# Two heads of a 64-wide attention at a time on TensorE, their products issued in turn

### What is the reference?

```python
def chunk_attention(q, k, v, rel_bias):          # cut; 256 tokens are 4 chunks, all within the band
    scores = jnp.einsum('bcqhd,bckhd->bhcqk', qc, kb).astype(jnp.float32) * (hd ** -0.5)
    ...
    scores = scores + bias[None, :, None, :, :]
    scores = jnp.where(valid[None, None, :, None, :], scores, NEG_INF)
    p = jax.nn.softmax(scores, axis=-1).astype(v.dtype)
    out = jnp.einsum('bhcqk,bckhd->bcqhd', p, vb)
```

### What was edited?

The step of one head becomes the step of a pair of heads, c = 0 to 7. A pair starts every three tiles, so both orders end within the same tiles. In a pair's score step the four products go in the order upper rows, lower rows, upper rows, lower rows of the array, the odd head into the bank `SB`; in the value step they alternate between the two column halves. The odd head's transposes go into `TB`, so the first pair's transposes now wait for the semaphore `std` at 3, which ACT raises when it has read `TB` for the norm. All semaphore counts follow.

```diff
-        for hd in range(A_HEADS):
-            steps += [(t + d, -hd, name, hd) for d, name in enumerate(("h2_bias", "h2_score", "h2_exp", "h2_prob", "h2_flip", "h2_val"))]
-            t += 1 + hd % 2
+        for c in range(A_HEADS // 2):
+            steps += [(t + 3 * c + d, c, name) for d, name in enumerate(("h2_bias", "h2_score", "h2_exp", "h2_prob", "h2_flip", "h2_val"))]
...
-            def h2_score(hd):
+            def h2_score(c):
...
-                e.matmul(SA[:, 0:T], q2[kk, ch, P:T], k2[kk, ch, :], start=True, stop=True)
-                e.matmul(SA[:, T:T + P], q2[kk, ch, 0:P], k2[kk, ch, 0:P], start=True, stop=True).then_inc(S["h2_score"], 1)
+                for kk, bank in ((upper, SA), (lower, SB)):
+                    e.matmul(bank[:, 0:T], q2[kk, c, P:T], k2[kk, c, :], start=True, stop=True)
+                for kk, bank in ((upper, SA), (lower, SB)):
+                    e.matmul(bank[:, T:T + P], q2[kk, c, 0:P], k2[kk, c, 0:P], start=True, stop=True).then_inc(S["h2_score"], 1)
...
+            def h2_flip(c):
+                if c:
+                    e.wait_ge(S["h2_pt"], 2 * c)
                 else:
                     e.wait_ge(S["turned_lo"], 2 * KD)
+                    e.wait_ge(S["std"], 3)
+                for b, bank in enumerate((TA, TB)):
+                    s = s2[b]
+                    e.wait_ge(S["h2_prob"], 4 * c + 2 * b + 2)
+                    e.transpose(bank[:, 0:P], s[:, 256:384], ident)
...
-                e.matmul(OB[r:r + 64, 0:T], v2[:, 0, c], pt[:, 0:T], start=True, stop=False, skip_group_check=True)
-                e.matmul(OB[r:r + 64, P:T], v2[:, 1, c], pt[:, T:], start=False, stop=True, skip_group_check=True).then_inc(S["h2_val"], 1)
+                for b, rows_ in enumerate((upper, lower)):
+                    e.matmul(OB[rows_, 0:T], v2[:, 0, own[b]], pt2[b][:, 0:T], start=True, stop=False, skip_group_check=True)
+                for b, rows_ in enumerate((upper, lower)):
+                    m = e.matmul(OB[rows_, P:T], v2[:, 1, own[b]], pt2[b][:, T:], start=False, stop=True, skip_group_check=True)
+                m.then_inc(S["h2_val"], 1)
...
-            def h2_mask(hd):
+            def h2_mask(c):
...
+                for b, bank in enumerate((SA, SB)):
+                    e.wait_ge(S["h2_score"], 2 * c + b + 1)
+                    e.wait_ge(S["h2_bias"], 2 * c + b + 1)
+                    e.scalar_tensor_tensor(s2[b], bank[:, 0:T + P], A_DIM ** -0.5, bias[b], ALU.mult, ALU.add).then_inc(S["h2_mask"], 1)
+                for b in range(2):
+                    e.wait_ge(S["h2_mask"], 6 * c + 1 + b)
+                    e.tensor_reduce(mx[b][:, 0:1], s2[b][:, 0:T], AX.X, ALU.max)
+                    e.tensor_reduce(mx[b][:, 1:2], s2[b][:, T:T + P], AX.X, ALU.max).then_inc(S["h2_mask"], 1)
...
-                e.copy(q2[r:r + 64, ch, :], OB[r:r + 64, 0:T]).then_inc(S["h2_out"], 1)
+                e.copy(q2[:, c, :], OB[:, 0:T]).then_inc(S["h2_out"], 1)
```

More of the change, by code:

```diff
@@ L452, in two_blocks @@
         steps = []
-        for hd in range(A_HEADS):
-            steps += [(t + d, -hd, name, hd) for d, name in enumerate(("h2_bias", "h2_score", "h2_exp", "h2_prob", "h2_flip", "h2_val"))]
-            t += 1 + hd % 2
-        for t, _, name, hd in sorted(steps, key=lambda x: (x[0], -x[1])):
-            place(min(t, FIRST["qm", 0] - 1), name, hd)
+        for c in range(A_HEADS // 2):
+            steps += [(t + 3 * c + d, c, name) for d, name in enumerate(("h2_bias", "h2_score", "h2_exp", "h2_prob", "h2_flip", "h2_val"))]
+        for t, c, name in sorted(steps):
+            place(min(t, FIRST["qm", 0] - 1), name, c)
         for n in range(12):
@@ L790, in hn_col @@
                 e.wait_ge(S["tn_sum"], 4)
+                e.wait_ge(S["h2_pt"], A_HEADS)
                 e.wait_ge(S["std"], 3)
@@ L804, in cv_col2 @@
                 e.matmul(TB[:, 0:T], ones, sumsq, start=True, stop=True).then_inc(S["norm_col"], 1)
-            def h2_score(hd):
-                ch, r = hd // 2, 64 * (hd % 2)
-                kk = slice(r, r + 64)
+            upper, lower = slice(0, 64), slice(64, P)
+            def h2_score(c):
                 e.wait_ge(S["qkv2"], 4)
                 e.wait_ge(S["qkv2"], 8)
-                if hd:
-                    e.wait_ge(S["h2_mask"], 3 * hd - 2)
+                if c:
+                    e.wait_ge(S["h2_mask"], 6 * c - 2)
@@ L823, in h2_flip @@
+                for kk, bank in ((upper, SA), (lower, SB)):
+                    e.matmul(bank[:, T:T + P], q2[kk, c, 0:P], k2[kk, c, 0:P], start=True, stop=True).then_inc(S["h2_score"], 1)
+            def h2_flip(c):
+                if c:
+                    e.wait_ge(S["h2_pt"], 2 * c)
                 else:
                     e.wait_ge(S["turned_lo"], 2 * KD)
-                e.transpose(TA[:, 0:P], s[:, 256:384], ident)
-                e.transpose(TA[:, P:2 * P], s[:, 0:P], ident)
-                e.transpose(TA[:, 2 * P:3 * P], s[:, P:T], ident).then_inc(S["h2_flip"], 1)
@@ L829, in h2_val @@
-            def h2_val(hd):
-                r, pt = 64 * (hd % 2), pt2[hd % 2]
-                c = slice(hd * A_DIM, (hd + 1) * A_DIM)
+                    e.wait_ge(S["std"], 3)
[3 more added lines that the diff above has]
+                    e.transpose(bank[:, 0:P], s[:, 256:384], ident)
+                    e.transpose(bank[:, P:2 * P], s[:, 0:P], ident)
+                    e.transpose(bank[:, 2 * P:3 * P], s[:, P:T], ident).then_inc(S["h2_flip"], 1)
@@ L832, in h2_val @@
+            def h2_val(c):
+                own = [slice(hd * A_DIM, (hd + 1) * A_DIM) for hd in (2 * c, 2 * c + 1)]
                 e.wait_ge(S["qkv2"], 12)
-                e.wait_ge(S["h2_pt"], hd + 1)
-                if hd:
-                    e.wait_ge(S["h2_out"], hd)
+                e.wait_ge(S["h2_pt"], 2 * c + 2)
+                if c:
+                    e.wait_ge(S["h2_out"], c)
                 else:
                     e.wait_ge(S["turned_lo"], 2 * KD)
-                e.matmul(OB[r:r + 64, 0:T], v2[:, 0, c], pt[:, 0:T], start=True, stop=False, skip_group_check=True)
@@ L870, in hm_val @@
                     e.wait_ge(S["mkv"], 8)
-                    e.wait_ge(S["h2_out"], A_HEADS)
+                    e.wait_ge(S["h2_out"], A_HEADS // 2)
                 for i in range(2):
@@ L1030, in qm_out @@
                 if u == 0:
-                    e.wait_ge(S["h2_val"], A_HEADS)
+                    e.wait_ge(S["h2_val"], A_HEADS // 2)
                 e.copy(pair(qm, u), z).then_inc(S["qm"], 1)
@@ L1276, in cv_silu2, with h2_exp, h2_pt, h2_out @@
                 yc_hi(3)
[L1278 to L1292, removed]
-                e.copy(q2[r:r + 64, ch, :], OB[r:r + 64, 0:T]).then_inc(S["h2_out"], 1)
+            def h2_exp(c):
+                for b in range(2):
+                    s, st = s2[b], stats[:, 16 * b:16 * b + 16]
+                    e.wait_ge(S["h2_mask"], 6 * c + 5 + b)
+                    e.activation(s[:, 0:T], s[:, 0:T], ACT.Exp, bias=st[:, 0:1], accum_out=st[:, 2:3])
+                    e.activation(s[:, T:T + P], s[:, T:T + P], ACT.Exp, bias=st[:, 1:2], accum_out=st[:, 3:4]).then_inc(S["h2_exp"], 1)
+            def h2_pt(c):
+                if c:
+                    e.wait_ge(S["h2_val"], c)
+                for b, bank in enumerate((TA, TB)):
+                    e.wait_ge(S["h2_flip"], 2 * c + b + 1)
+                    e.copy(pt2[b], bank[:, 0:T + P]).then_inc(S["h2_pt"], 1)
+            def h2_out(c):
+                e.wait_ge(S["h2_val"], c + 1)
+                e.copy(q2[:, c, :], OB[:, 0:T]).then_inc(S["h2_out"], 1)
             def ao_hi(c):
-                e.wait_ge(S["h2_out"], 4 * c + 4)
+                e.wait_ge(S["h2_out"], 2 * c + 2)
                 if c == 0:
@@ L1311, in hm_pt @@
                 e.wait_ge(S["hm_flip"], m + 1)
-                e.wait_ge(S["hm_val"], m) if m else e.wait_ge(S["h2_val"], A_HEADS)
+                e.wait_ge(S["hm_val"], m) if m else e.wait_ge(S["h2_val"], A_HEADS // 2)
                 e.copy(pt_mem, TA[:, :]).then_inc(S["hm_pt"], 1)
@@ L1826, in cv_silu2 @@
                 yc_lo(3)
-            def h2_mask(hd):
[L1829 to L1834, removed]
+            def h2_mask(c):
+                mx = [stats[:, 16 * b:16 * b + 2] for b in range(2)]
+                if c:
+                    e.wait_ge(S["h2_flip"], 2 * c)
                 else:
@@ new lines, in h2_mask, with h2_prob @@
+                for b in range(2):
+                    e.wait_ge(S["h2_mask"], 6 * c + 1 + b)
+                    e.tensor_reduce(mx[b][:, 0:1], s2[b][:, 0:T], AX.X, ALU.max)
+                    e.tensor_reduce(mx[b][:, 1:2], s2[b][:, T:T + P], AX.X, ALU.max).then_inc(S["h2_mask"], 1)
+                for b in range(2):
+                    e.wait_ge(S["h2_mask"], 6 * c + 3 + b)
+                    e.tensor_scalar(mx[b], mx[b], -1.0, None, ALU.mult).then_inc(S["h2_mask"], 1)
+            def h2_prob(c):
+                for b in range(2):
```

(14 more changed lines are left out.)

### What did one profiled run look like?

How to read it: one execution, slowest core, us unless ns; L and a number is a source line. 1 busy time by engine, 2 the same in 40 slices (tenths; PEclk the granted TensorE clock), 3 DMA queues, 4 the chain that set the end, 5 groups by cost and what they waited for, 6 DMA issues and landing times.

```text
span 2615.1 us, 34888 instructions
## 1 busy us (share of the span) xinstructions
PE 2578.4 (99%) x14868; PEld 2257.8 (86%) x14868; DVE 1613.6 (62%) x1747; ACT 1199.4 (46%) x1364; POOL 206.8 (8%) x222
## 2 busy tenths in 40 slices
PE   6999999999999999999999999999999999999998
PEld 5989998888998889999777988888888888888887
DVE  6555666555555675699765455555577764577754
ACT  3444445444343456444554344434455543455543
POOL 3600011110000020000000000000011100011100
PEclk8999999999999999999999999999999999999999
DMA  6566545554455756555555546656555555555554
GB/s 213 181 211 204 167 137 188 172 197 164 149 176 177 261 189 216 181 190 192 181 174 179 193 157 207 205 199 223 190 190 187 192 193 192 194 185 185 180 190 145
DMA packets 352890, 490.69 MB, mean 188 GB/s; under 512 B 8416, under 2 KB 227168, under 8 KB 352224
## 3 DMA queue, kind: packets, MB, share of 16 engines
q1 hardware_dynamic: 340976, 463.96, 53.6%
q10 hardware_dynamic: 10736, 21.37, 2.5%
q0 software_dynamic: 1024, 3.15, 0.4%
HBM read 484.25 MB, written 4.19 MB: 187 GB/s over the span
## 4 chain that ended last, share of the span: by engine, by line
PE 97%; DVE 2%; ACT 1%; DMA 0%; issue 0%; SPq 0%; DVEq 0%; ACTq 0%
PE bank L590 24%; PE bank L592 24%; PE bank L591 24%; PE bank L653 13%; PE bank L654 6%; DVE sq L1643 1%; PE bank L756 1%; PE bank L743 0%; PE bank L815 0%; PE bank L838 0%; DMA x<-x 0%; PE bank L707 0%; PE bank L741 0%; PE bank L874 0%; PE bank L850 0%; PE bank L742 0%
## 5 line engine op out<-in xcount | busy, mean ns | idle before, releaser
L1407 DVE TENSOR_TENSOR w_lo<-w_raw,w_hi 128x2048 fp32r<-128x2048 f32 (+1 forms) x442 | 998.8, 2261 | 734.2 <-ACT w_hi L906 734.0
L906 ACT ACTIVATE w_hi<-w_raw 128x2048 fp32r<-128x2048 f32 (+2 forms) x445 | 837.5, 1884 | 686.7 <-PE bank L592 555.4
L653 PE MATMUL bank<-hn,w_hi 128*128 128x512 f32 x1408 | 493.6, 396 | 0.1
L654 PE MATMUL bank<-hn,w_lo 128*128 128x256 f32 x1408 | 392.8, 279 | 0.0
L653 PEld LDWEIGHTS bank<-hn,w_hi 128*128 128x128 f32 x1408 | 264.3, 188 | 64.2 <-DVE hn L1878 0.4
L590 PE MATMUL bank<-h_hi,w_hi 128*128 128x256 f32 x1040 | 297.9, 286 | 15.1 <-DVE h_lo L1411 15.1
L592 PE MATMUL bank<-h_hi,w_lo 128*128 128x256 f32 x1040 | 295.5, 284 | 0.0
L591 PE MATMUL bank<-h_lo,w_hi 128*128 128x256 f32 x1040 | 295.5, 284 | 0.0
L654 PEld LDWEIGHTS bank<-hn,w_lo 128*128 128x128 f32 x1408 | 265.1, 188 | 0.1
L590 PEld LDWEIGHTS bank<-h_hi,w_hi 128*128 128x128 f32 x1040 | 200.8, 193 | 17.1 <-issue 9.6
L591 PEld LDWEIGHTS bank<-h_lo,w_hi 128*128 128x128 f32 x1040 | 200.9, 193 | 0.0
(11 more groups left out here) (362 smaller groups left out, 4474.2 us busy)
## 6 DMA issues: line engine op xcount, KB each, us to landing
w_raw<-w_in SPq DMA_DIRECT2D x168, 1024.0 KB, 5.1
w_raw<-w_up SPq DMA_DIRECT2D x88, 1024.0 KB, 5.1
w_raw<-w_down SPq DMA_DIRECT2D x40, 1024.0 KB, 5.0
w_raw<-w_merge SPq DMA_DIRECT2D x32, 1024.0 KB, 5.5
w_raw<-w_nsa_out SPq DMA_DIRECT2D x16, 1024.0 KB, 5.0
w_raw<-w_out SPq DMA_DIRECT2D x16, 1024.0 KB, 5.1
w_raw<-w_mem_kv SPq DMA_DIRECT2D x16, 1024.0 KB, 5.4
w_raw<-w_o SPq DMA_DIRECT2D x16, 1024.0 KB, 5.1
```

What stands on the lines that cost most here:

```text
L653: e.matmul(bank[:, :], hi[:, kk, cols], mv.both[:, a + kk, :], start=a + kk == 0, stop=True, skip_group_check=True)
L654: m = e.matmul(bank[:, T:], lo[:, kk, cols], mv.hi[:, a + kk, :], start=False, stop=True, skip_group_check=True)
L906: e.activation(hi, src, ACT.Copy).then_inc(S["w_hi"], 1)
L1407: e.tensor_tensor(lo, src, hi.bitcast(F32), ALU.subtract).then_inc(S["w_lo"], 1)
```

### How long did it take before?

| | before |
|---|---|
| median of 3 runs | 2621.32 us |
| the profiled execution's own time | 2616.95 us |
| its span in the profile | 2615.1 us |
| PE busy | 2578.4 us, 99% of the span |
| DVE / ACT / POOL busy | 1613.6 / 1199.4 / 206.8 us (62% / 46% / 8%) |
| chain that ended last | PE 97%, DVE 2%, ACT 1% |
| 1290 to 1452 us (most of the attention of block 2) | PE busy 160.62 of 162.00 us, DVE 96.91, ACT 83.14, granted clock 1.00 |
| PE's only listed wait for another engine, 1262 to 1452 us | 1.4 us, once: transpose L825 for DVE L1851 |

### What was expected?

PE was taken to bound the stretch, busy for 160.62 of 162.00 us. The terms -5.4 - 7 + 1.5 gave about 11 us faster, 2610.5 us, shaded to 2611.5 us, range 2607 to 2619.

### Faster or slower?

Run time went down by 0.64%.

The change made the kernel faster: 2602.90 us (median of 4 runs, 2601.92 to 2607.45) against 2620.55 us for the kernel before beside it, a ratio of 0.9936 with a 95% interval of 0.9921 to 0.9951. The profiled execution of the change took 2607.45 us with a span of 2605.5 us, 9.6 us less than the span before.

What follows compares the result with a forecast made beforehand.

Steps and rivals of the forecast that it cites:

- Entering and leaving the half shape once per pair instead of once per head: Score and value steps: shape switches cost PE 0.67 us a head; once per pair saves 8 x 0.67 = 5.4 us.
- Overlap of the two halves: Score and value steps: products on different halves of the array run at once, 7 us less in the sum.
- the likeliest case: Whole kernel: 2611.5 us, shaded from the sum's 2610.5 us because overlap is unproven for these fp32 products.
- The added wait for the norm's bank: First pair's transposes: PE must wait about 2.6 us until ACT has read the norm's bank.
- mostly vanish: The table's later 1.4 us wait, through DVE, should mostly go in the added delay: net 1.2 to 2 us.
- Bursts of two heads' masks, exponentials and copies: Two heads' work in one burst: given nothing, as weights' low parts are made two tiles ahead.
- The way to slower: Half changes inside steps cost 3 x 0.17 us in 16 steps, 8 us, no overlap: 2625.5 us; slower by over 0.2%: 0.08.

Runs made afterwards that it cites:

- second trace: The kernel before, unedited, profiled once more: span 2616.3 us, median 2616.67 us of 9 runs.
- the second one: The change, unedited, measured again beside the kernel before on another occasion: 2604.24 us against 2616.67 us, ratio 0.9951.

### Why was the prediction wrong, and by how much?

The main cause of the measured gain: two heads' small products run on the two halves of the array wholly at the same time, so a pair costs PE what one head cost. A pair's score products held PE for 0.63 + 0.22 us, where one head's had taken 0.62 + 0.22. With both heads put on the same half of the array and all else kept, the two steps took 1.50 and 1.45 us instead of 0.85 and 0.80, which is 10.4 us over 16 steps, and the kernel was back at 2617.4 us, within 0.1% of the kernel before. By the traces the overlap is worth 10.1 us of the 14 that the change gains ahead of the feed-forward stage, and pairing less its waits the other 3.8.

- **Entering and leaving the half shape once per pair instead of once per head: 5.4 us forecast.** Right as far as the runs can tell. Pairing without the overlap, with its added waits of 2.0 us, was 3.8 us ahead of the kernel before in the trace; 5.4 - 2.0 gives 3.4.
- **Overlap of the two halves: 7 us forecast, 10.4 measured. This is the step that failed.** That the halves run at once was right; how much of a step that hides was not. No run shows the 7 us of the sum, which was the author's estimate; in its place the traces show all of the second head hidden, 0.65 us a step, 10.4 us over the 16 steps. With the even head's products all put ahead of the odd head's, the steps still took 0.64 + 0.22 and 0.59 + 0.22 us: no product of the odd head waited for its turn. With 10.4 in place of 7 the sum gives about 14 us, close to 2607 us, the edge of the stated range; the likeliest case had also been shaded by 1 us towards no overlap.
- **The added wait for the norm's bank, 2.6 us, and the later one shrinking by most of 1.4 us: net 1.2 to 2 us forecast.** The first was 2.52 us; the second shrank only from 1.38 to 0.82, net 2.0 us. So the net came out at the upper end, and "mostly vanish" was wrong: 0.56 us of it went. The prediction was right in kind that both belong to one chain. With the norm's sums moved to another bank the wait came back as a single one of 4.0 us, so that choice of bank earned nothing.
- **The half clock behind the wait was not in the forecast.** Behind the 2.52 us wait the granted clock was about half of full speed for some 3 us, 1.6 us lost. In the first pair of traces it cancels, since the kernel before lost as much in block 1 and this execution of the change didn't. Nor is it the added wait's alone: in its second trace the kernel before had such a stretch behind its own 1.4 us wait.
- **Bursts of two heads' masks, exponentials and copies: nothing forecast.** Right: no wait of PE for the parts of a weight tile appears in this stretch.
- **The way to slower, a price for each change of half within a step, 8 us:** it didn't occur; the records of the two halves lie beside each other at no cost.

The balance: -10.4 for the overlap, -5.4 for pairing (the forecast's figure, which the traces bear out to 0.4 us), +2.0 of waits, -13.8 us; the start of the feed-forward stage moved by 14.0 us, and two profiled executions that match in everything else differ by 13.9 us. The first comparison's 17.6 us holds 3.6 us more than that and the second one's 12.4 us holds 1.6 less. The first half of the feed-forward stage takes 247.4 or 251.9 us, and the same kernel with the change was traced with both; how many executions of each side fell on which value moves a median by this much. That this makes up the 3.6 us is argued and not shown, since only profiled executions tell it. So the measured 2602.9 us lay below the forecast range for one reason that is shown, the overlap taken 3.4 us too small, and by a rest of about 4 us for which the likely reason is that the forecast didn't allow for executions that differ by 4.5 us in a stage that the change doesn't touch. What makes that stage take one value or the other stays open; no run tried it.

### What carries over to other kernels?

If products need only half the rows or half the columns of the array, put two independent ones, on different halves, into the same step: here the second was free, and their order within the step didn't matter. Price the sharing of a bank that a shortcut of this kind brings by the whole chain that frees it, because here a wait moved away from one place came back in full where that chain ended. And compare two traces at landmarks ahead of and behind the changed stretch, since here unrelated stages differed by more than a fourth of the effect.

### What did the runs show of the hardware?

- Products on different halves of the array started together even with the first head's products all ahead of the second's in the program: four 256-column records held PE for 0.63 us in turn, 0.64 us one head after the other, and 1.06 us on one half. In the trace of the kernel with one head after the other, all four records of the two 256-column products start ahead of the first 128-column record (1329.19 us), although one 128-column product stands between them in the program.
- The full-width product behind a half-height step held PE for 0.43 us instead of 0.23 at the full clock, 0.20 us more, in all kernels, although nothing waits there.
- A wait of 2.5 us was followed by some 3 us at a granted clock of about half of full speed in the change (0.54 from 1286 to 1289 us), and the same wait of 2.5 us by none in the kernel with both heads on one half. The 2.83 us wait in block 1 has both outcomes as well (0.58 before, 1.00 after). A wait of only 1.4 us has them too: in the second trace of the kernel before, the clock was 0.50 from 1310.5 to 1313.5 us behind the wait that ended at 1308.5, and in its first trace 1.00. The length of such a wait alone doesn't say whether the clock falls. Three such stretches, compared record by record with a trace at full speed, cost 1.6 us each, and the longer one behind the 4.0 us wait cost 2.5.
- The first half of the feed-forward stage (704 high-part products and as many low-part ones) took 247.4 or 251.9 us with the same kernel, PE idle for 1.6 us in both and the granted clock at 1.00: two rates, 1.8% apart, held evenly over the whole half. What sets the rate stays open.
